# Expert outputs through two copies of the row sums, with the down weights stationary in 64-column halves

## What was changed

- There are two copies of the sums in DRAM. `scr_f[0]` starts as before, `scr_f[1]` starts as zeros, stored earlier in the kernel. Even jobs add into the first and odd jobs into the second, so an add waits only for the add of two jobs before, which wrote the same copy.
- The down product has the weights stationary, in halves of 64 columns (columns 8 apart), and the hidden values moving: 32 products of 96 columns in place of 4 of 512. y then comes out with its columns on partitions. It goes to the banks of `pyl` for even jobs and to `px` for odd ones.
- VectorE turns y back in blocks of 32x32 (`turn_y`), and ScalarE moves it with twelve copies of 32x256 into 96 rows, scaled by the gate weight (`weigh`). VectorE's own scaling of one half is gone. `read_list` writes the gate weights once for each group of 32 partitions.
- At the end the even copy is loaded once the last even add has landed, the odd copy after the last odd add; TensorE adds the two in PSUM by products with the identity, and the layer norm of the prompt tiles reads PSUM. VectorE takes up a tile after ScalarE's second pass over it, not after the first.

```diff
@@ -894,9 +894,10 @@
     last.then_inc(m.pieces_ready, 1)
     ch.link(nc.vector.tensor_reduce(found[:, :, 1], entry[:, :, 3:6], AX, ALU.add))
     for r in range(RUNS):
-        last = nc.vector.tensor_copy(m.row_weight[32 * r:32 * (r + 1), s, :], found[:, r, :])
-    ch.link(last)
-    nc.vector.tensor_scalar(m.row[:, s:s + 1], m.row_weight[0:CAP, s, 0:1], float(TT), None, ALU.add).then_inc(m.weight_ready, 1)
+        nc.vector.tensor_scalar(m.row[32 * r:32 * (r + 1), s:s + 1], found[:, r, 0:1], float(TT), None, ALU.add)
+    for quad in range(QUADS):
+        last = nc.vector.tensor_copy(m.piece_weight[32 * quad:32 * (quad + 1), s, :], found[:, :, 1])
+    last.then_inc(m.weight_ready, 1)
 
 
 def gather(nc, m, pool, job):
...
@@ -1190,6 +1192,9 @@
                 sp.dma_start(g_up1[:], m.g_up[P:LG, :]).then_inc(g_up_loaded, 16)
                 sp.dma_start(gn_g[:], m.vec["gn_g"].broadcast_to([P, DC])).then_inc(gn_loaded, 16)
                 sp.dma_start(gn_b[:], m.vec["gn_b"].broadcast_to([P, DC])).then_inc(gn_loaded, 16)
+                zeros = m.cnt[:].rearrange("p r e -> p (r e)").unsqueeze(1).broadcast_to([P, D // (4 * E), 4 * E])
+                for t0, n in TOK_TILES:
+                    sp.dma_start(m.scr_f[1][t0:t0 + n, :].rearrange("t (r c) -> t r c", c=4 * E), zeros[0:n]).then_inc(m.zeros_stored, 16)
                 for t in range(5):
                     sp.wait_ge(row_taken, use["tail", t] + 1)
                     if t == 0:
...
@@ -2214,6 +2223,9 @@
     f_at = lambda i: place(m, EXPERT_FLOATS * (1 + i), 2, D)
     f = [f_at(i)[:, 0, :] for i in range(NT)]
     f_scaled = [f_at(i)[:, 1, :] for i in range(NT)]
+    f_odd = [m.expert_down[1 + i if i != 3 else 0][:, 0, :] for i in range(NT)]
+    f_sum = (pl.rearrange("p b n -> p (b n)"), pgu.rearrange("p b n -> p (b n)"), pyl.rearrange("p b n -> p (b n)"),
+             pl.rearrange("p b n -> p (b n)"))
     f_unused = [place(m, EXPERT_FLOATS * (1 + i) + KD * FE, 2, D) for i in range(TM)]
     ORDER = (NT - 1,) + tuple(range(TM))
     ln2_g, ln2_b = (m.expert_down[(E - SLOTS) % SLOTS][:, i, :] for i in range(2))
...
@@ -2313,38 +2328,47 @@
         q, s = job.q, job.s
         pe.wait_ge(hid_ready, q + 1)
         pe.wait_ge(m.down_loaded[job.slot], job.filled)
-        for c in range(2):
-            if job.has_before(1):
-                pe.wait_ge((y_act, y_dve)[c], q)
+        if job.has_before(2):
+            pe.wait_ge(y_turned, 2 * (q - 1))
+        for k in range(KD):
+            bank, at = (0, k) if k < KA else (1, k - KA)
             for j in range(2):
-                last = nc.tensor.matmul(pyl[0:CAP, c, :], hid[:, s % 2, j, :], m.expert_down[job.slot][:, j, c * 512:(c + 1) * 512],
-                                        start=(j == 0), stop=(j == 1))
-            last.then_inc(y_done, 1)
-
-    def weigh_act(act, job):
+                for half in range(2):
+                    last = nc.tensor.matmul(py_t[s % 2][bank][64 * half:64 * half + 64, at * CAP:(at + 1) * CAP],
+                                            m.expert_down[job.slot][:, j, 512 * half + k:512 * half + 512:KD], hid[:, s % 2, j, :],
+                                            start=(j == 0), stop=(j == 1))
+            if k in (KA - 1, KD - 1):
+                last.then_inc(y_done, 1)
+
+    def turn_y(dve, job):
         q, s = job.q, job.s
-        act.wait_ge(y_done, 2 * q + 1)
+        for bank, (k0, k1) in enumerate(((0, KA), (KA, KD))):
+            dve.wait_ge(y_done, 2 * q + bank + 1)
+            if job.has_before(2) and bank == 0:
+                dve.wait_ge(y_weighed, q - 1)
+            nc.vector.transpose(y_pieces[:, s % 2].rearrange("p r (c k) -> p r k c", k=KD)[:, :, k0:k1, :],
+                                py_t[s % 2][bank][:, 0:(k1 - k0) * CAP].rearrange("p (k r t) -> p r k t", r=RUNS, t=32)).then_inc(y_turned, 1)
+
+    def weigh(act, job):
+        q, s = job.q, job.s
+        act.wait_ge(y_turned, 2 * q + 2)
         act.wait_ge(weight_ready, q + 1)
         if job.has_before(2):
             act.wait_ge(added[s % 2], 16 * job.pair)
-        nc.scalar.activation(y_list[:, s % 2, 0:512], pyl[0:CAP, 0, :], ACT.Copy, scale=row_weight[0:CAP, job.l, 1:2]).then_inc(y_act, 1)
-
-    def weigh_dve(dve, job):
-        q, s = job.q, job.s
-        dve.wait_ge(y_done, 2 * q + 2)
-        dve.wait_ge(weight_ready, q + 1)
-        if job.has_before(2):
-            dve.wait_ge(added[s % 2], 16 * job.pair)
-        nc.vector.tensor_scalar(y_list[:, s % 2, 512:1024], pyl[0:CAP, 1, :], row_weight[0:CAP, job.l, 1:2], None, ALU.mult).then_inc(y_dve, 1)
+        for quad in range(QUADS):
+            for r in range(RUNS):
+                last = nc.scalar.activation(y_list[32 * r:32 * (r + 1), s % 2, QW * quad:QW * (quad + 1)],
+                                            y_pieces[32 * quad:32 * (quad + 1), s % 2, r, :], ACT.Copy,
+                                            scale=piece_weight[32 * quad:32 * (quad + 1), job.l, r:r + 1])
+        last.then_inc(y_weighed, 1)
 
     def add_rows(pool, job):
         q, s = job.q, job.s
-        pool.wait_ge(y_act, q + 1)
-        pool.wait_ge(y_dve, q + 1)
-        if job.has_before(1):
-            pool.wait_ge(added[(s + 1) % 2], 16 * job.before)
+        pool.wait_ge(y_weighed, q + 1)
+        if job.has_before(2):
+            pool.wait_ge(added[s % 2], 16 * job.pair)
         pool.sem_inc(waits_over)
-        nc.gpsimd.indirect_dma_start(m.scr_f, bass.IndirectOffsetOnAxis(ap=row[:, job.l:job.l + 1], axis=0), y_list[:, s % 2, :], None,
+        nc.gpsimd.indirect_dma_start(m.scr_f[s % 2], bass.IndirectOffsetOnAxis(ap=row[:, job.l:job.l + 1], axis=0), y_list[:, s % 2, :], None,
                                      bounds_check=TT - 1, oob_is_err=False, compute_op=ALU.add).then_inc(added[s % 2], 16)
 
     def sync(sp):
...
@@ -2369,13 +2393,17 @@
             sp.dma_start(o_gate.rearrange("p k f -> p (k f)"), pick(m.exp_gate)).then_inc(o_weights_loaded, 16)
             sp.dma_start(o_up.rearrange("p k f -> p (k f)"), pick(m.exp_up)).then_inc(o_weights_loaded, 16)
             sp.dma_start(o_down.rearrange("p j d -> p (j d)"), pick(m.exp_down)).then_inc(o_weights_loaded, 16)
+        sp.wait_ge(gu_done, E)
+        sp.wait_ge(added[0], 16 * (E // 2))
+        for i in ORDER:
+            t0, n = TOK_TILES[i]
+            sp.dma_start(f[i][0:n, :], m.scr_f[0][t0:t0 + n, :]).then_inc(f_loaded[i], 16)
         each_job(sp, body)
         sp.wait_ge(overflow_over, 1)
-        for b in range(2):
-            sp.wait_ge(added[b], 16 * (E // 2))
+        sp.wait_ge(added[1], 16 * (E // 2))
         for i in ORDER:
             t0, n = TOK_TILES[i]
-            sp.dma_start(f[i][0:n, :], m.scr_f[t0:t0 + n, :]).then_inc(f_loaded[i], 16)
+            sp.dma_start(f_odd[i][0:n, :], m.scr_f[1][t0:t0 + n, :]).then_inc(odd_loaded[i], 16)
         for at, i in enumerate(ORDER):
             t0, n = TOK_TILES[i]
             sp.wait_ge(out_ready, at + 1)
...
@@ -2427,6 +2455,28 @@
             last.then_inc(o_y_done, 1)
         each_job(pe, body)
 
+        def sum_rows(i, src, first):
+
+            for c in range(2):
+                last = nc.tensor.matmul(f_sum[i][:, c * 512:(c + 1) * 512], m.ident[:], src[:, c * 512:(c + 1) * 512],
+                                        start=first, stop=not first)
+            return last
+
+        pe.wait_ge(overflow_over, 1)
+        pe.wait_ge(hid_ready, E)
+        pe.wait_ge(y_turned, 2 * E)
+        for i in range(TM - 1):
+            pe.wait_ge(f_loaded[i], 16)
+            sum_rows(i, f[i], True)
+        for i in range(TM):
+            if i == TM - 1:
+                pe.wait_ge(f_loaded[i], 16)
+                pe.wait_ge(square_ready, 1)
+                pe.wait_ge(scaled, 2)
+                sum_rows(i, f[i], True)
+            pe.wait_ge(odd_loaded[i], 16)
+            sum_rows(i, f_odd[i], False).then_inc(f_summed, 1)
+
     def vector(dve):
         ch = Chain(dve, m.vector_step, m.vector_count)
 
...
@@ -2468,7 +2518,7 @@
                     dve.wait_ge(m.f_stored[i], 16)
             if q < 4:
                 count_jobs(q)
-            weigh_dve(dve, Job(q))
+            turn_y(dve, Job(q))
             if q + 2 == E:
                 gate_mul(dve, Job(q + 1))
 
...
@@ -2503,23 +2553,23 @@
         dve.wait_ge(ln2_loaded, 32)
         i, n = NT - 1, B
         dve.wait_ge(f_loaded[i], 16)
+        dve.wait_ge(odd_loaded[i], 16)
+        nc.vector.tensor_tensor(f[i][0:n, :], f[i][0:n, :], f_odd[i][0:n, :], ALU.add).then_inc(stats_ready, 1)
+        dve.wait_ge(stats_ready, 1)
         for c in range(2):
             last = nc.vector.bn_stats(stats[0:n, c, :], f[i][0:n, c * 512:(c + 1) * 512])
         last.then_inc(stats_ready, 1)
-        dve.wait_ge(stats_ready, 1)
+        dve.wait_ge(stats_ready, 2)
         nc.vector.bn_aggr(aggr[0:n, i, 0:2], stats[0:n, :, :]).then_inc(stats_ready, 1)
-        dve.wait_ge(stats_ready, 2)
+        dve.wait_ge(stats_ready, 3)
```

(59 more changed lines are left out.)

## The program it belongs to

```python
D_MODEL = 1024; D_EXPERT = 256; N_EXPERTS = 64; TOP_K = 8
...
    def block_fn(args):
        t_idx, g, e = args
        xb = x2d[t_idx]
        hb = jax.nn.silu(xb @ exp_gate[e]) * (xb @ exp_up[e])
        return (hb @ exp_down[e]) * g[:, None]

    yb = lax.map(block_fn, (buf_t.reshape(n_blocks, MOE_BLOCK), buf_g.reshape(n_blocks, MOE_BLOCK), block_e))
    routed = jax.ops.segment_sum(yb.reshape(P, -1), buf_t, num_segments=T)
    shared = (jax.nn.silu(x2d @ sh_gate) * (x2d @ sh_up)) @ sh_down
    return shared + routed
...
    x = layer_norm(ALPHA * x + f.astype(x.dtype), lp["ln2_g"], lp["ln2_b"])
```

## Baseline

| | |
|---|---|
| time, median of 3 runs | 1113.84 us (1110.35 to 1115.84) |
| profiled execution | 1114.7 us, span 1112.7 us |
| busy share of the span | TensorE 93%, VectorE 66%, ScalarE 20%, GpSimd 29% |
| largest share of the chain that ended last | DMA scr_f<-arena,row 42% |
| DMA | 278.78 MB, mean 251 GB/s |

### Its profile

The page is one execution under the profiler, slowest core; times in us unless marked ns, Lnnn a source line. Parts: engine busy times, 40 slices in busy tenths (PEclk is TensorE's granted clock), DMA queues, the critical chain, the costliest instruction groups (busy, mean ns, idle before and its releaser), DMA issues.

```text
span 1112.7 us, 32972 instructions
## 1 busy us (share of the span) xinstructions
PE 1031.2 (93%) x14430; PEld 752.1 (68%) x14431; DVE 729.0 (66%) x1720; ACT 225.7 (20%) x468; POOL 320.0 (29%) x327
## 2 busy tenths in 40 slices
PE   7999998897899999899999999989999999999990
PEld 6877787675754468487776677666777777776760
DVE  0789969698865786979555665465656655555625
ACT  2146421122447211001100111010111111100114
POOL 2000010000000001525444444344444444444520
PEclk9999999889769999899999999999999999999995
DMA  7221132220246528679999999999999999999734
GB/s 221 76 58 56 40 85 55 43 82 5 66 143 232 188 106 351 223 285 387 390 386 386 378 387 388 372 355 370 390 389 380 380 396 381 393 388 379 213 56 164
DMA packets 89413, 278.78 MB, mean 251 GB/s; under 512 B 22447, under 2 KB 47504, under 8 KB 64429
## 3 DMA queue, kind: packets, MB, share of 16 engines
q1 hardware_dynamic: 71941, 239.29, 55.8%
q0 software_dynamic: 16384, 34.14, 12.5%
q10 hardware_dynamic: 944, 3.24, 0.8%
HBM read 258.80 MB, written 34.52 MB: 264 GB/s over the span
## 4 chain that ended last, share of the span: by engine, by line
DMA 43%; PE 16%; DVE 12%; issue 6%; ACT 2%; POOLq 1%; POOL 0%; SPq 0%; DVEq 0%; ACTq 0%
DMA scr_f<-arena,row 42%; PE ph L2292 4%; PE ph L1506 2%; PE ph L2320 2%; DVE w_exp L166 2%; PE pst L1402 1%; DMA x_area<-scr_x,piece_row 1%; PE pt L1421 1%; PE ph L1488 1%; PE pz_late L1446 1%; PE pz_late L1447 1%; PE pt L1415 1%; PE pt L1424 0%; DVE arena L2134 0%; PE pz_late L1529 0%
## 5 line engine op out<-in xcount | busy, mean ns | idle before, releaser
L2292 PE MATMUL ph<-arena,w_exp 128*64 128x96 f32 x8192 | 356.2, 248 | 10.9 <-issue 10.9
L2292 PEld LDWEIGHTS ph<-arena,w_exp 128*64 128x64 f32 x8192 | 343.0, 139 | 20.3 <-issue 15.6
L2320 PE MATMUL ph<-w_exp,arena 128*96 128x512 f32 x512 | 235.1, 602 | 3.2 <-ACT arena L2330 2.0
L910 POOL DMA_INDIRECT x_area<-scr_x,piece_row x192 | 200.3, 1043 | 72.5 <-issue 72.5
L2347 POOL DMA_INDIRECT scr_f<-arena,row x64 | 94.7, 1480 | 271.7 <-DVE arena L2338 222.9
L2338 DVE TENSOR_SCALAR arena<-ph,row_weight 96x512 f32<-96x512 f32 x64 | 47.8, 746 | 190.9 <-DMA scr_f<-arena,row 171.1
L510 PE MATMUL pz<-w_exp 128*128 128x260 f32 x672 | 158.1, 393 | 0.3 <-ACT w_exp L325 0.3
L2320 PEld LDWEIGHTS ph<-w_exp,arena 128*96 128x96 f32 x512 | 78.2, 162 | 112.9 <-issue 104.3
L510 PEld LDWEIGHTS pz<-w_exp 128*128 128x128 f32 x672 | 129.2, 195 | 23.2 <-issue 2.7
L2277 DVE STREAM_TRANSPOSE arena<-x_area 128x768 f32<-128x768 f32 x64 | 101.5, 1586 | 25.8 <-DMA x_area<-scr_x,piece_row 24.9
L2330 ACT ACTIVATE arena<-ph,row_weight 96x512 f32<-96x512 f32 x64 | 43.8, 684 | 329.2 <-DMA scr_f<-arena,row 311.4
(11 more groups left out here) (357 smaller groups left out, 1053.6 us busy)
## 6 DMA issues: line engine op xcount, KB each, us to landing
w_exp<-in_exp_up_dram SPq DMA_DIRECT2D x64, 1024.0 KB, 11.5
w_exp<-in_exp_down_dram SPq DMA_DIRECT2D x64, 1024.0 KB, 12.2
w_exp<-in_exp_gate_dram SPq DMA_DIRECT2D x64, 1024.0 KB
w_exp<-in_w_in_dram SPq DMA_DIRECT2D x22, 512.0 KB, 3.7
w_exp<-in_x_prompt_dram SPq DMA_DIRECT2D x8, 512.0 KB, 4.9
w_exp<-in_w_out_dram SPq DMA_DIRECT2D x2, 2048.0 KB, 11.7
x_area<-scr_x,piece_row POOLq DMA_INDIRECT x192
scr_x<-arena SPq DMA_DIRECT2D x4, 512.0 KB
```

The lines of the kernel that those rows point to most:

```text
L910: nc.gpsimd.indirect_dma_start(m.x_pieces[:, s, r, :], None, m.scr_x1.rearrange("t (q c) -> (t q) c", q=QUADS), bass.IndirectOffsetOnAxis( ...
L2292: last = nc.tensor.matmul(pgu[64 * half:64 * half + 64, s % 2, (2 * part + j) * CAP:(2 * part + j + 1) * CAP], w[job.slot][:, k, f0:P * ha ...
L2320: last = nc.tensor.matmul(pyl[0:CAP, c, :], hid[:, s % 2, j, :], m.expert_down[job.slot][:, j, c * 512:(c + 1) * 512], start=(j == 0), sto ...
```

## On the chip

Slower: a run takes 2.8% more time than it did.

The changed kernel takes 1143.3 us (median, 1139.4 to 1151.1) against 1114.15 us for the kernel before: ratio 1.0275, 95% interval 1.0247 to 1.0304, slower. The prediction was 1076 us, faster.

What follows compares the result with a forecast made beforehand. The prediction took TensorE to set the pace in the expert stage, with the DMA engines already full. Its sum was 1113.8 - 46 (stage) + 8 (end) = 1076 us, range 1058 to 1100.

Steps and rivals of the forecast that it cites:

- The down product becomes 64 instructions of 96 columns, the form and number that take 2.87 us.: Expert stage, TensorE: the down product falls from 3.67 us to 2.87, saving 0.80 us a job, 51 us in 64 jobs.
- No gap worth naming; dropping the order between adds pays nothing.: Expert stage: TensorE sets the pace, a job each 9.4 us; the adds' chain runs equally fast, so unordering them gains nothing alone.
- Even at today's rate the loads allow about 40 us; I take 46.: Expert-stage weight loads: DMA is full, six slots' lead of some 40 us can be spent once; saving taken as 46 us.
- A loop of about 8 us, just under TensorE's period.: Each job's ScalarE copies (twelve, 4.8 us), sigmoid, two products and turn form a loop of about 8 us, which fits barely.
- The end, +8 us.: After the last job: turn and copies in place of one product, about +5.5 us; sums of two copies with loads, about +3.
- The strongest way to the other side: copies of 0.6 us, about 1165 us.: Rival: small copies with partition offsets take 0.6 us, not 0.40; loop 10.4 us a job, about 1165 us; slower given 0.09.

## Looking back

### Why the prediction was wrong

Main cause of the measured outcome: the down product did not become shorter, it became longer, because its stationary columns lie 8 floats apart. Before, four products of 512 columns (8 instructions) took 3.6 us of TensorE per job; the 64 narrow instructions take 4.0 us, since with this step TensorE gets through one weight load each 63 ns (218 ns for one, overlapped) in place of 42 ns (137 ns for one) with adjacent columns. TensorE had set the pace, and a job went from 9.36 to 9.64 us, about 17 of the 29 us that the kernel lost; the end cost 9 more. The step alone is not the whole story: with adjacent columns (the outputs then come in another order) the kernel still took 1140.4 us, for the reason in the third point.

- *"The down product becomes 64 instructions of 96 columns, the form and number that take 2.87 us."* This step failed. The row it was taken from was of the same shape but of another layout: those loads read every second float, the new ones every eighth. The term of -0.80 us a job measured +0.3 to +0.4. With adjacent columns the product did take 2.7 us where no pause fell into it, so the instruction form was judged rightly and its layout was not looked at. The Trainium skill, page "SBUF — State Buffer", section "Door 1: The DMA port swizzle", says that SBUF has lines of 16 bytes, that each access that crosses to a new line pays, and that one can stride for free as far as 4 float32. By that rule steps of 1 and 2 are free and 8 is not, and the traces agree: 137, 138 and 218 ns. That the lines are the reason is not shown by a run, and a step of 4 was not run.
- *"No gap worth naming; dropping the order between adds pays nothing."* Wrong by a useful amount. It was read from 20 us of the timeline; between 600 and 800 us TensorE lost 3.4 and 5.3 us of 100, and in the rows read the next down product begins at 869.91 us and not 869.98, so a job takes 9.36 us and not 9.4. With only the two copies of the sums the kernel takes 1105.2 us, ratio 0.9893. TensorE, 94.7 to 99.1 us busy of 100 in the windows from 600 to 1000 us, is 100 in that run. The two halves of the change thus pull apart: the two copies bring about 9 us, the new down product with its turn and copies costs about 38 (1143.3 - 1105.2).
- *"Even at today's rate the loads allow about 40 us; I take 46."* This step failed too, though the slow product hid it. The bandwidth of the weight DMAs was looked at and the instructions were not. The new form has 394 TensorE instructions a job in place of 282. With adjacent columns, which take the slow weight loads away, TensorE paused at the end of nearly each block of 254 instructions, and a block came each 6.2 us. With hardly any weight DMAs (and six of ScalarE's twelve copies) the pauses were gone, a block took 5.4 us, and the kernel 1057.7 us; with full DMAs and six copies it took 1121.5. So beside full DMA engines the instructions of such a stream of short ones come too late, and the layout mended alone did not bring the predicted time. Full engines alone do not make pauses: with the 512-column products and two copies of the sums (DMA share 1.02) there were none. The Trainium skill, page "Runtime: NRT & Kernel Launch", section "Instruction fetch mechanics", says that each engine's instructions are refilled in blocks of 16 KiB (256 instructions) by its own DMA queue, which the packets of 16.4 KB and the 254 instructions bear out. It also calls the cost of a block boundary mostly hidden; with adjacent columns it was a pause of 0.2 to 1.3 us with DMA full, and not to be seen at a DMA share of 0.46 to 0.50.
- *"A loop of about 8 us, just under TensorE's period."* ScalarE's copies, its sigmoid, the two products and the turn do form a loop; its size was 8.9 us, since twelve copies take 6.2 us and not 4.8: a copy of 256 columns takes 506 ns and not 400. The slope of 1.1 ns a column came from copies of 96 and 128 partitions that read PSUM; the new ones read SBUF on 32 partitions, and which of these makes the difference was not separated. The loop did not bind in the middle of the changed kernel: with six copies in place of twelve that took 1136.9 us against 1143.3, and at the end and in the first jobs TensorE's waits fell from 11.4 to 3.8 us. It would have been the next limit. With adjacent columns, hardly any weight DMAs and all copies the time was 1100.8 us, 43 more than with six.
- *The end, +8 us.* Measured +9.1 after the last product (6.2 of them from the turn and the last copies). Besides, the last job's sigmoid waits 4.4 us behind the copies of the job before, which the sum left out.
- *"The strongest way to the other side: copies of 0.6 us, about 1165 us."* The direction came true and the reason did not: the copies took 0.5 us, and the loop was not what slowed the kernel. Nor does the time follow from the loop that it names: 64 jobs of 10.4 in place of 9.36 us would be 67 us more, and about 1188 us with the end.

What stays open: why the kernel before, with its slower stream of instructions, had some pauses at all (5.7 us between 600 and 1000 us, where two followed one another 126 or 127 pairs apart) and lost them with the two copies of the sums at the same DMA share; whether the engines, their queues or the memory behind them hold an instruction block back; and how short the stage would be with adjacent columns, fewer copies and the loads and instructions as they are. No kernel with adjacent columns that also puts the outputs in order was run.

### What to carry to other kernels

Take a duration from a row only where the access pattern matches as well as the shape; here the step between stationary columns made a product of 2.7 us one of 4.0, and the gain that was forecast was 0.80. Mending one limit shows the next: with adjacent columns the kernel gained only 3 us, since behind the slow loads the instruction blocks came at nearly the same pace. When a product is cut into more and shorter instructions in a stage that already fills the DMA engines, count the instructions and look for idle time without a releaser ("issue") at a constant number of instructions: here, 254 apart, these were blocks that arrived late. And a chain that has the same pace as the busiest engine is not free: taking the order between adds off let TensorE run without a gap and gave 1%.

### What the runs showed of the hardware that was not expected

- LDWEIGHTS of 64 float32 columns, 128 partitions: 137 ns adjacent, 138 to 140 ns at a step of 2, 218 ns at a step of 8, the last also with DMA at 0.88. In a row, one passes each 42 ns (adjacent or step 2) or each 63 ns (step 8).
- With adjacent columns TensorE paused 0.2 to 1.3 us at nearly each end of 254 instructions at a DMA share of 1.02 (one block each 6.2 us, 41 instructions a microsecond), at only some of these points (once 2.6 us) at 0.91 to 0.94, and not at 0.46 to 0.50 (one block each 5.4 us). With 30 instructions a microsecond and a share of 1.02 there was no pause in one kernel and 7 in 400 us in another.
- ScalarE's copy of 32x256 float32 from SBUF to SBUF took 506 ns; its sigmoid of 128x192 from PSUM took 331 ns.
- After a wait of TensorE of 2.3 us the granted clock was 0.55 for 3.5 us and then 1.00, and a product of 5.5 us took 7.0.
